# Recurrence: head 1 in the opposite partition half, and the inverse's sum made in SBUF

## The chip, the cores and the metric

The kernel runs on one core of a Trainium2 chip. The metric is the device time of one execution in microseconds (us), as the median of several runs. Engines are named as in the profile: PE is TensorE (its matrix multiplications; PEld its weight loads), DVE is VectorE, ACT is ScalarE, POOL is GpSimd, SP issues most DMAs.

## The reference

One inference step of a small hybrid model, for a prompt of 512 tokens and 8 samples of 4 tokens, 1024 channels, all in fp32. The first layer mixes time with RWKV-7 (16 heads of 64), the second with sparse attention; behind each is a mixture of experts. The change lies in the first layer's recurrence:

```python
def wkv7_scan(r, w, k, v, a, b, s0):
    def step(s, inp):
        r_t, w_t, k_t, v_t, a_t, b_t = inp
        sa = jnp.einsum('bhij,bhj->bhi', s, a_t)
        s = s * w_t[:, :, None, :] + sa[..., None] * b_t[:, :, None, :] + v_t[..., None] * k_t[:, :, None, :]
        return s, jnp.einsum('bhij,bhj->bhi', s, r_t)
...
    y, s = wkv7_scan(heads(r), decay, heads(k), heads(v), -kk, kk * a_h, s0)
```

## The kernel before

The recurrence is not run token by token. The prompt's 512 tokens are cut into 8 chunks of 64; inside a chunk the recurrence is a triangular system, whose inverse T is built from products of 64x64 matrices, and only the state goes from chunk to chunk. The 16 heads are worked on in 8 pairs; head h of a pair has its channels in partition half h. Chunk n = 2q + r, with q from 0 to 3 and r from 0 to 1, has its tokens in partition half r once they have been turned onto the partitions. So a pair has 16 units (q, h, r), and a step of the inverse is 16 matmuls of 64x64.

Four pieces of work on different pairs stand side by side in an iteration `it` of 8 stages s (`pe_rwkv`, L913; `act_rwkv`, `dve_rwkv`): preparation of pair a = it + 1, inverse of pair b = it, post of pair c = it - 1, tail of pair d = it - 2. Iteration -1 (`pe_first_pair`, L887) has only pair 0's preparation, between the products for r, k and v. Each engine goes through its instructions in the order in which they are written, and semaphores tie the engines together.

Preparation (`pe_prep_in`, `pe_first`, `pe_second`, and act and dve counterparts): two decay products (L1135, L1136), each in two halves, of which the second waits for ACT's tanh (L1375, L1376) of the first; a head sum (L1079); a block sum (L1085), which waits for DVE's L1431; in stage 3 v and the decayed kk are turned (16 transpositions, L1159), in stage 4 k and b (16, L1093); ACT copies what was turned (tokV, AV, tokk, tokb), and the grams (L1165, L1099, L1105) give U, Rb, Ak, Rk, L and Lp by masks on DVE. A transposition takes a head's 64 channels and 128 tokens (two chunks) and writes 128 partitions, so that both chunks of a q land in the halves where they belong.

Inverse (`pe_inverse`, L1200): with U strictly upper and Lp its transpose within blocks of 16, stages 0 to 2 square both (L1223, L1224), stage 0 also makes Ak times v (L1226), and stages 1 to 3 add one factor to T, as T + Lp T (L1228, the sum on DVE at L1256). All of these take operands from a half and write the same half. ACT copies U, Lp and AV back (L1243 to L1246). T's first value, U plus the identity, is made by DVE in the preparation (L1453). Stages 4 to 7 widen T from blocks of 16 to 64; they are not changed but for semaphore counts.

Post (`pe_post`, L1266): W and U of each chunk (L1277, 128 wide, same half to same half), the chunk matrices At and DB (L1285 to L1289, then DVE L1351 to L1356), RP (L1295, DVE L1359) and Y0 (L1303, L1304); `pe_chunk` (L1324) and `dve_chunk` (L1331) carry the state through the 8 chunks. `pe_sample` does the samples' tokens beside it (L1517 to L1540). L666 makes a part of the conditioning vectors.

On fp32 operands a matmul of 64 columns stands in the profile as two instructions (two passes), a transposition as one.

Of the kernel before, what the change touches and what calls it, by code (L numbers as in the profile page):

```python
# [75 lines left out]
def allocate(nc, ctx, io):  # L76
# [110 lines left out]
    B.Y0 = sb(st, "Y0", [128, NQ, 2, HD])  # L187
# [7 lines left out]
    B.UVm = B.WU[:, 0:2].rearrange("p q h k j -> p (q h k) j")  # L195
# [656 lines left out]
TILES4 = [(h, r) for h in range(2) for r in range(2)]  # L852

# [59 lines left out]
def pe_rwkv(pe, B):  # L913
# [158 lines left out]
def pe_first(pe, B, a, c, d, s):  # L1072
# [14 lines left out]
    if prep and s == 4:  # L1087
        pe.wait_ge(S("tok_ev"), 2 * a + 1)
        pe.wait_ge(S("prep_dve"), 6 * a + 6)
        for i in range(2):  # L1090
            for q in range(NQ):
                for h in range(2):
                    mm = pe.transpose(bank[5 + h][:, at(NQ * i + q)], B.BK[hs(h), i, at(q, 128)], ident[hs(h), hs(h)])  # L1093
                    if (i, q) == (1, NQ - 1):
                        mm.then_inc(S("tok_mm"), 1)
    if prep and s == 5:
        pe.wait_ge(S("gram_ev"), 3 * a + 1)
        for q, h, r in UNITS4:
            mm = pe.matmul(bank[5 + h][hs(r), at(q, 128)], B.BK[hs(h), 0, chunk(q, r)], B.AR[a % 2][hs(h), :, chunk(q, r)], start=True, stop=True)  # L1099
# [49 lines left out]
def pe_second(pe, B, a, b, c, d, s):  # L1149
# [3 lines left out]
    if prep and s == 3:  # L1153
        pe.wait_ge(S("prep_dve"), 6 * a + 4)
        pe.wait_ge(S("prep_dve"), 6 * a + 5)
        for i, src in enumerate([B.rkv[2][:, a], B.AR[a % 2][:, 0]]):
            for q in range(NQ):
                for h in range(2):
                    mm = pe.transpose(bank[5 + h][:, at(NQ * i + q)], src[hs(h), at(q, 128)], ident[hs(h), hs(h)])  # L1159
                    if (i, q) == (1, NQ - 1):  # L1160
                        mm.then_inc(S("tok_mm"), 1)
    if prep and s == 4:
        pe.wait_ge(S("tok_ev"), 2 * a + 2)
        for q, h, r in UNITS4:
# [34 lines left out]

def pe_inverse(pe, B, b, s):  # L1200
# [7 lines left out]
    else:  # L1208
        if s in (1, 2, 3):
            pe.wait_ge(S("inv_act"), 5 * b + s)  # L1210
        if s in (5, 7):
            pe.wait_ge(S("inv_act"), 5 * b + (s + 3) // 2)
        if s >= 2:
            pe.wait_ge(S("inv_dve"), 7 * b + s - 1)
    if s in (4, 6):
        for n in range(4):
            pe.transpose(bank[0][:, at(n, 128)], Tt[:, n // 2, n % 2 * 2:n % 2 * 2 + 2].rearrange("p q t -> p (q t)"), B.ident[:])
    for q, h, r in UNITS4:
        p, i = hs(r), at(h * NQ + q)
        turned, n = hs(q % 2), 2 * h + q // 2  # L1220
        if s <= 2:
            if s < 2:
                pe.matmul(bank[0][p, i], Lp[p, h, q], U[p, h, q], start=True, stop=True)  # L1223
            mm = pe.matmul(bank[2][p, i], U[p, h, q], Lp[p, h, q], start=True, stop=True)  # L1224
        if s == 0:
            mm = pe.matmul(bank[1][p, i], B.Ak[p, h, q], B.tokV[b % 2][p, q, hs(h)], start=True, stop=True)  # L1226
        if s in (1, 2, 3):
            mm = pe.matmul(bank[1][p, i], Lp[p, h, q], Tt[p, h, q], start=True, stop=True)  # L1228
        if s in (4, 6):
            mm = pe.matmul(bank[1 + r][turned, at(n)], L[p, h, q], Tt[p, h, q], start=True, stop=True)  # L1230
        if s in (5, 7):
# [5 lines left out]
def act_inverse(act, B, b, s):  # L1237
    S, bank = B.sem, B.bank
    flat = lambda t: t.rearrange("p h q t -> p (h q t)")
    if s in (0, 1, 2, 4, 6):  # L1240
        act.wait_ge(S("inv_mm"), 16 * b + 2 * s + 2)
        if s < 2:
            act.activation(flat(B.U[:]), bank[0], ACT.Copy)  # L1243
        if s == 0:
            act.activation(B.AV[b % 2][:, :, :, 1, :], bank[1].rearrange("p (h q i) -> p q h i", h=2, q=NQ), ACT.Copy)
        act.activation(flat(B.Lp[:]) if s <= 2 else B.Ti.rearrange("p n r t -> p (n r t)"), bank[2 if s <= 2 else 0], ACT.Copy).then_inc(S("inv_act"), 1)  # L1246


def dve_inverse(dve, B, b, s):
    S, bank = B.sem, B.bank  # L1250
    quad = lambda i: bank[i].rearrange("p (h q t) -> p h q t", h=2, q=NQ)
    Tt = B.Tt[b % 2]
    if s:
        dve.wait_ge(S("inv_mm"), 16 * b + 2 * s + 2)
    if s in (1, 2, 3):
        dve.tensor_tensor(Tt[:], quad(1), Tt[:], ALU.add).then_inc(S("inv_dve"), 1)  # L1256
    if s in (4, 6):
        m = B.offu[16 if s == 4 else 32]
        dve.tensor_tensor(B.X, B.ps[:, 1:3, 0:256].rearrange("p r (n t) -> p r n t", n=NQ),
                          m[:].unsqueeze(1).unsqueeze(1).to_broadcast([128, 2, NQ, CH]), ALU.mult).then_inc(S("inv_dve"), 1)  # L1260
    if s in (5, 7):
        T2 = Tt[:].rearrange("p h (n q) t -> p q (h n) t", q=2)
        dve.tensor_tensor(T2, B.ps[:, 1:3, 0:256].rearrange("p q (n t) -> p q n t", n=NQ), T2, ALU.add).then_inc(S("inv_dve"), 1)


def pe_post(pe, B, c, s):  # L1266
    S, bank = B.sem, B.bank
    x = c % 2
    if s == 0:
        pe.wait_ge(S("inv_dve"), 7 * (c + 1))  # L1270
        pe.wait_ge(S("inv_act"), 5 * c + 1)
# [3 lines left out]
        for q, h, r in UNITS4:  # L1275
            n = 2 * q + h
            mm = pe.matmul(bank[3 + n // 4][hs(r), at(n % 4, 128)], B.Tt[x][hs(r), h, q], B.AV[x][hs(r), q, h].rearrange("s k j -> s (k j)"),  # L1277
                           start=True, stop=True)
            if n == 7:
                mm.then_inc(S("post_mm"), 1)  # L1280
    if s == 1:
        pe.wait_ge(S("post_act"), 2 * c + 1)
        for q in range(NQ):
            for h, r in TILES4:
# [2306 lines left out]
```

## Time and profile before

| | us |
|---|---|
| runs shown, median (lowest to highest of 3) | 1826.5 (1822.4 to 1834.4) |
| profiled execution, span from first to last instruction | 1824.3 |
| recurrence in it (iterations 0 to 9), about | 262 to 627 |
| PE busy in the span | 1708.8 (94%) |
| DVE busy | 652.9 (36%) |
| ACT busy | 521.7 (29%) |

The profile page gives the profiled execution's span; a time of its own beside it is not shown. A busy PE is not a PE at its peak: matmuls are pipelined, their ends are modelled, and a group's busy time reaches to the modelled end of its last pass.

### The profile page before, as it was taken

What the parts mean: (1) busy time and instruction counts of PE and PEld (TensorE: products, weight loads), DVE (VectorE), ACT (ScalarE), POOL (GpSimd) and SP (SyncE); (2) the same over time, 40 slices, a digit from 0 to 9 for tenths busy, and PEclk for the clock granted to TensorE, in tenths of its full rate; (3) what the DMA queues carried; (4) which work ended last, traced back from release to release, by engine and by line L of the source; (5) the groups of instructions that cost most, each with busy time, mean ns of one, the idle gap of its engine ahead of it and who ended that gap; (6) DMA issues with size and microseconds to landing.
All of it is one profiled execution on the core that took longest, in us unless ns stands there. A gap on an engine that the chain in (4) does not pass through costs nothing.

```text
span 1824.3 us, 53901 instructions
## 1 busy us (share of the span) xinstructions
PE 1708.8 (94%) x23793; PEld 1366.5 (75%) x23793; DVE 652.9 (36%) x1688; ACT 521.7 (29%) x1337; POOL 148.4 (8%) x219
## 2 busy tenths in 40 slices
PE   5999999999998898999999999999999989999996
PEld 3877777777776576999987764687776777999984
DVE  4341115777775333111112500313886241111114
ACT  3112213333332113111112400313998131111113
POOL 2111100000000002000000100000332002000002
PEclk8999999999999998999999999998999989999998
DMA  8665846333444588999999795355000389999944
GB/s 321 205 228 202 274 122 193 108 108 109 123 115 146 161 224 330 414 416 417 418 396 231 206 240 144 120 141 138 2 2 2 102 339 354 415 415 418 418 175 176
DMA packets 195433, 413.66 MB, mean 227 GB/s; under 512 B 53702, under 2 KB 135330, under 8 KB 186722
## 3 DMA queue, kind: packets, MB, share of 16 engines
q1 hardware_dynamic: 176434, 358.08, 57.0%
q0 software_dynamic: 11040, 39.85, 6.0%
q10 hardware_dynamic: 7760, 12.79, 1.9%
q8 instruction: 160, 2.62, 0.6%
q14 instruction: 39, 0.32, 0.1%
HBM read 356.97 MB, written 57.91 MB: 227 GB/s over the span
## 4 chain that ended last, share of the span: by engine, by line
PE 43%; issue 8%; ACT 5%; DVE 3%; DMA 1%; POOL 1%; DVEq 0%; another core or an unknown queue 0%; ACTq 0%; SPq 0%; POOLq 0%
PE bank L2089 12%; PE bank L2084 6%; PE bank L2102 5%; PE bank L2108 4%; PE bank L1792 3%; PE bank L3010 3%; PE bank L3157 1%; ACT region_a L3258 1%; ACT region_a L3268 1%; POOL x_slots L1913 1%; PE bank L3121 1%; PE bank L2938 1%; PE bank L2076 1%; ACT kvtok L3258 1%; PE bank L2120 1%
## 5 line engine op out<-in xcount | busy, mean ns | idle before, releaser
L2084 PE MATMUL bank<-wg,slot_x 128*32 128x384 f32 x1056 | 119.3, 492 | 1.7 <-issue 0.9
L2089 PE MATMUL bank<-wg,slot_x 128*32 128x128 f32 x1056 | 120.8, 275 | 0.0
L2089 PE MATMUL bank<-wu,slot_x 128*32 128x128 f32 x1056 | 119.6, 273 | 0.4 <-issue 0.4
L2089 PEld LDWEIGHTS bank<-wg,slot_x 128*32 128x32 f32 x1056 | 116.2, 111 | 3.0 <-issue 0.5
L2084 PE MATMUL bank<-wu,slot_x 128*32 128x384 f32 x1056 | 118.2, 488 | 0.0
L2089 PEld LDWEIGHTS bank<-wu,slot_x 128*32 128x32 f32 x1056 | 113.5, 110 | 0.9 <-issue 0.9
L649 PE MATMUL bank<-xm,wp 128*128 128x272 f32 x480 | 113.8, 395 | 0.1
L2108 PE MATMUL bank<-wd,actT 128*32 128x256 f32 (+1 forms) x640 | 107.3, 326 | 0.0
L2102 PE MATMUL bank<-wd,actT 128*32 128x384 f32 x960 | 106.7, 486 | 0.0
L649 PEld LDWEIGHTS bank<-xm,wp 128*128 128x128 f32 x480 | 90.1, 190 | 21.2 <-issue 2.7
L2550 DVE COPY actT<-bank 128x192 f32<-128x192 f32 x30 | 10.7, 358 | 225.3 <-PE bank L2120 225.3
L2321 ACT ACTIVATE ys<-bank 128x384 f32<-128x384 f32 x32 | 15.7, 490 | 261.0 <-PE bank L2108 261.0
L2887 PE MATMUL bank<-region_a,fT 128*128 128x512 f32 x192 | 82.7, 593 | 0.0
L2108 PEld LDWEIGHTS bank<-wd,actT 128*32 128x32 f32 x640 | 70.1, 110 | 16.7
L2544 DVE TENSOR_TENSOR act<-bank,act 128x384 f32<-128x384 f32 x32 | 17.8, 558 | 156.8 <-PE bank L2089 156.8
L2887 PEld LDWEIGHTS bank<-region_a,fT 128*128 128x128 f32 x192 | 36.4, 190 | 45.7 <-issue 45.7
L1224 PE MATMUL bank<-Lp,U 64*64 64x64 f32 x768 | 63.4, 220 | 0.0
L1224 PEld LDWEIGHTS bank<-Lp,U 64*64 64x64 f32 x768 | 61.0, 136 | 0.4 <-issue 0.4
L3289 POOL TENSOR_SCALAR region_a<-region_a 128x128 f32<-128x128 f32 (+3 forms) x48 | 35.0, 728 | 320.0 <-DVE region_a L3434 320.0
L657 ACT ACTIVATE rkv<-bank 128x272 f32<-128x272 f32 x48 | 18.9, 397 | 147.0 <-PE bank L649 138.3
L649 PE MATMUL bank<-rkv,wp 128*128 128x272 f32 x256 | 60.2, 394 | 0.0
L3010 PE MATMUL bank<-fT,region_a 128*128 128x272 f32 x256 | 58.9, 393 | 0.0
(678 smaller groups left out, 3990.1 us busy)
## 6 DMA issues: line engine op xcount, KB each, us to landing
wg<-in_moe_w_gate_dram SPq DMA_DIRECT2D x22, 2048.0 KB, 17.2
wu<-in_moe_w_up_dram SPq DMA_DIRECT2D x22, 2048.0 KB, 17.4
wd<-in_moe_w_down_dram SPq DMA_DIRECT2D x22, 2048.0 KB, 17.9
xT<-in_ada_w_dram SPq DMA_DIRECT2D x40, 1024.0 KB, 5.3
w<-in_moe_w_gate_dram SPq DMA_DIRECT2D x10, 2048.0 KB, 16.9
fT<-in_moe_w_up_dram SPq DMA_DIRECT2D x10, 2048.0 KB, 16.5
gall<-in_moe_w_down_dram SPq DMA_DIRECT2D x10, 2048.0 KB, 17.6
wp<-in_rwkv_w_rkv_dram SPq DMA_DIRECT2D x24, 512.0 KB, 4.3
```

Of the source, the lines that this page charges most:

```text
L649: mm = pe.matmul(B.bank[rkv_bank(n)][:, 0:HALF], B.wp[g % WP][:, k, :], B.xm[g // KT][:, k, half(h)], start=k == 0, stop=k == KT - 1)
L657: act.activation(B.rkv[g // KT][:, g % KT, half(h)], B.bank[rkv_bank(n)][:, 0:HALF], ACT.Copy).then_inc(S("rkv_ev"), 1)
L1224: mm = pe.matmul(bank[2][p, i], U[p, h, q], Lp[p, h, q], start=True, stop=True)
L1792: mm = pe.matmul(B.bank[out_bank(q)][:, 0:HALF], w[k], x[:, k, half(h)], start=k == 0, stop=k == KT - 1)
L2084: mm = pe.matmul(ps[32 * j:32 * j + 32, 0:GW], x[:, k, 32 * j:32 * j + 32], w[:, k, 0:GW], start=k == 0, stop=k == KT - 1)
L2089: mm = pe.matmul(ps[96:128, q * 128:(q + 1) * 128], x[:, kk, 32 * q:32 * q + 32], w[:, kk, GW:FF], start=kk == 0, stop=kk == KT - 1)
L2102: mm = pe.matmul(bank[4 + b][32 * j:32 * j + 32, 0:384], act_piece(a, k, j), w[:, k, b * 384:(b + 1) * 384], start=k == 0, stop=k == 3)
L2108: mm = pe.matmul(bank[4 + b2][96:128, at:at + n], act_piece(a, k, q), w[:, k, col:col + n], start=k == 0, stop=k == 3)
L2887: mm = pe.matmul(bank[4 + n % 4], B.fT[:, k, cols(t)], B.wkv[:, k, c * 512:(c + 1) * 512], start=k == 0, stop=k == KT - 1)
L3010: mm = pe.matmul(bank[n % 8][:, 0:HALF], B.wq[j % 2][:, k, :], B.fT[:, k, half(h)], start=k == 0, stop=k == KT - 1)
L3258: act.activation(dst, src, ACT.Copy).then_inc(S("pt_ev"), 1)
L3289: return eng.tensor_scalar(v, v, B.sm[u % NSC][:, h:h + 1], B.gates[:, i, g:g + 1], ALU.mult, ALU.mult)
```

## The change

Head 1's units move to the opposite partition half: chunk (q, r) of head 1 has its tokens in half 1 - r. Where the products of stages 0 to 3 took a half to the same half, each head now takes half p to half p ^ h, so that head 0 works on the two quadrants on the diagonal of the array and head 1 on the two off it; every product swaps head 1's halves. For this v, k and b of head 1 are turned in two pieces (`pe_turned_swapped`), and post's WU and Y0 have the head ahead of the chunk.

T's sum is no longer added by DVE into PSUM's result. DVE makes Li = Lp + I in SBUF, PE makes T as Li times T, and ACT copies T back. T's first value is made in stage 0 by two accumulating products with the identity. Ak times v moves from stage 0 to stage 3, where the inverse's matmuls are written between those of Y0 (`pe_third`, `pe_rows_beside`); between its two halves PE waits for its own first half of Y0. ysq shares memory with km and kk of the preparation, for which a wait and a drain are added; no time of the text rests on these two.

```diff
+def pe_turned(pe, B, row, h, q, n, last):
+
+    mm = pe.transpose(B.bank[5 + h][:, at(n)], row[hs(h), at(q, 128)], B.ident[hs(h), hs(h)])
...
+def pe_turned_swapped(pe, B, row, q, n, last):
+
+    m0 = pe.transpose(B.bank[6][hs(0), at(n)], row[hs(1), chunk(q, 1)], B.ident[hs(1), hs(1)])
+    m1 = pe.matmul(B.bank[6][hs(1), at(n)], row[hs(1), chunk(q, 0)], B.ident[hs(1), hs(1)], start=True, stop=True)
...
         for i in range(2):
             for q in range(NQ):
-                for h in range(2):
-                    mm = pe.transpose(bank[5 + h][:, at(NQ * i + q)], B.BK[hs(h), i, at(q, 128)], ident[hs(h), hs(h)])
...
+                pe_turned(pe, B, B.BK[:, i], 0, q, NQ * i + q, (i, q) == (1, NQ - 1))
+                pe_turned_swapped(pe, B, B.BK[:, i], q, NQ * i + q, (i, q) == (1, NQ - 1))
...
+        for q in range(NQ):
+            pe_turned(pe, B, B.rkv[2][:, a], 0, q, q, False)
+            pe_turned_swapped(pe, B, B.rkv[2][:, a], q, q, False)
+        for q in range(NQ):
+            for h in range(2):
+                pe_turned(pe, B, B.AR[a % 2][:, 0], h, q, NQ + q, q == NQ - 1)
...
+            for k in range(2):
+                for r in range(2):
+                    mm = pe.matmul(bank[6][hs(r ^ k), at(2 * q + k)], B.BK[hs(1), 1, chunk(q, r)], B.AR[a % 2][hs(1), k, chunk(q, r)], start=True, stop=True)
...
+def pe_first_total(pe, B, h, q, p, first):
+    y = B.U[hs(p), h, q] if first else B.id64[hs(p)]
+    return pe.matmul(B.bank[1 + h][hs(p ^ h), at(q)], B.id64[hs(p)], y, start=first, stop=not first)
...
+def pe_total(pe, B, b, h, q, p):
+    return pe.matmul(B.bank[1 + h][hs(p ^ h), at(q)], B.Li[hs(p), h, q], B.Tt[b % 2][hs(p), h, q], start=True, stop=True)
...
+    pe_rows_beside(pe, B, b, c, 0)
+    if post:
+        pe.wait_ge(S("post_mm"), 20 * c + 14)
+    pe_rows_beside(pe, B, b, c, 1)
...
+    def upper(h, q, p):
+        return pe.matmul(bank[0][hs(p ^ h), at(NQ * h + q)], Lp[hs(p), h, q], U[hs(p), h, q], start=True, stop=True)
+
+    def lower(h, q, p):
+        return pe.matmul(bank[1 + h][hs(p ^ h), at(NQ + q)], U[hs(p), h, q], Lp[hs(p), h, q], start=True, stop=True)
+
+    if s < 3:
+        for q, p in CROSSED:
+            if s < 2:
+                mm = upper(0, q, p)
...
+            else:
+                lower(0, q, p)
+            lower(1, q, p)
+        if s > 0:
+            pe.wait_ge(S("inv_dve"), 7 * b + s)
+        for q in range(NQ):
+            for h, p in TILES4:
+                mm = pe_total(pe, B, b, h, q, p) if s else pe_first_total(pe, B, h, q, p, True)
...
+        if s < 2:
+            pe.wait_ge(S("inv_mm"), inv_count(b, s) - 4)
+            for q, p in CROSSED:
+                m0, m1 = lower(0, q, p), upper(1, q, p)
...
+    if s < 2:
+        act.activation(B.U[:].rearrange("p h q t -> p (h q t)"), B.bank[0], ACT.Copy)
+    if s < 3:
+        act.activation(B.Lp[:].rearrange("p h q t -> p h (q t)"), ps[:, 1:3, 256:512], ACT.Copy).then_inc(S("inv_act"), 1)
+    if s < 4:
+        ins = act.activation(B.Tt[b % 2][:].rearrange("p h q t -> p h (q t)"), ps[:, 1:3, 0:256], ACT.Copy)
...
-    if s in (1, 2, 3):
-        dve.tensor_tensor(Tt[:], quad(1), Tt[:], ALU.add).then_inc(S("inv_dve"), 1)
+    if s < 3:
+        dve.wait_ge(S("inv_act"), 9 * b + 2 * s + 1)
+        dve.tensor_tensor(B.Li[:].rearrange("p h q t -> p (h q) t"), B.Lp[:].rearrange("p h q t -> p (h q) t"),
+                          B.id64[:].unsqueeze(1).to_broadcast([128, 2 * NQ, CH]), ALU.add).then_inc(S("inv_dve"), 1)
...
-        dve.drain()
-        dve.tensor_tensor(n8(B.Tt[a % 2]), n8(B.U), m8(B.id64[:]), ALU.add)
```

How the turns of stages 3 and 4 stand on PE in an iteration, before (L1159 and L1093 are the turns, a last number is a repetition):

```order
L1159 MATMUL bank<-ident,rkv 128x64 x8
L1159 MATMUL bank<-ident,AR 128x64 x8
L1324 MATMUL bank<-STh,At 64x64 x2
L1217 MATMUL bank<-ident,Tt 128x128 x4
L1230 MATMUL bank<-Tt,L 64x64 x16
L1324 MATMUL bank<-STh,At 64x64 x2
L666 MATMUL bank<-xT,cact 32x256 x8
L1093 MATMUL bank<-ident,BK 128x64 x16
L1530 MATMUL bank<-ident,XAR 64x64
```

And in the changed kernel, from the last turn of v in stage 3 to the first three turns of k in stage 4 (L859 is `pe_turned`, L866 and L867 the two of `pe_turned_swapped`):

```order
L859 MATMUL bank<-ident,rkv 128x64
L866 MATMUL bank<-ident,rkv 64x64
L867 MATMUL bank<-ident,rkv 64x64
L859 MATMUL bank<-ident,AR 128x64 x8
L1432 MATMUL bank<-STh,At 64x64 x2
L1333 MATMUL bank<-ident,Tt 128x128 x4
L1338 MATMUL bank<-Tt,L 64x64 x16
L1432 MATMUL bank<-STh,At 64x64 x2
L667 MATMUL bank<-xT,cact 32x256 x8
L859 MATMUL bank<-ident,BK 128x64
L866 MATMUL bank<-ident,BK 64x64
L867 MATMUL bank<-ident,BK 64x64
```

One group of sixteen became eight groups of three; in stage 3 the first eight became four groups of three and the other eight stayed together.

On ACT, stages 1 to 4 of an iteration before (Lp and U are the inverse's copies, fT the preparation's):

```order
L1386 ACTIVATE fT<-fT,half_cols 128x544
L1243 ACTIVATE U<-bank 128x512
L1246 ACTIVATE Lp<-bank 128x512
L1389 ACTIVATE fT<-fT 128x544
L1390 ACTIVATE fT<-fT 128x544
L1391 ACTIVATE fT<-fT 128x544
L1392 ACTIVATE fac<-fT 128x8
L1393 ACTIVATE facs<-fT 128x8
L1246 ACTIVATE Lp<-bank 128x512
L1342 ACTIVATE Y<-bank 128x512
L1396 ACTIVATE tokV<-bank 128x2x4x64
```

And in the changed kernel:

```order
L1496 ACTIVATE fT<-fT,half_cols 128x544
L1351 ACTIVATE U<-bank 128x512
L1353 ACTIVATE Lp<-bank 128x512
L1355 ACTIVATE Tt<-bank 128x512
L1499 ACTIVATE fT<-fT 128x544
L1500 ACTIVATE fT<-fT 128x544
L1501 ACTIVATE fT<-fT 128x544
L1502 ACTIVATE fac<-fT 128x8
L1503 ACTIVATE facs<-fT 128x8
L1353 ACTIVATE Lp<-bank 128x512
L1355 ACTIVATE Tt<-bank 128x512 x2
L1357 ACTIVATE AV<-bank 128x2x4x64
```

T's copies stand behind those of Lp, and AV's stands in stage 3; in stage 0, ahead of these rows, U, AV and Lp became U, Lp and Tt, with the two tanh of the decay behind them as before.

## Rows read from the trace of the kernel before

**Rows 1.** The page: span, and busy time, share and instructions of each engine.

```profile
span 1824.3 us, 53901 instructions
...
PE 1708.8 (94%) x23793; PEld 1366.5 (75%) x23793; DVE 652.9 (36%) x1688; ACT 521.7 (29%) x1337; POOL 148.4 (8%) x219
```

**Rows 2.** Windows, iteration 3 and iteration 7: length, busy time by engine, clock, DMA.

```profile
386.00:429.50 43.50, 39.95 (x1052) 32.09 (x1052) 31.15 (x60) 16.24 (x32) 2.00 (x2) 1.00 0.38 113
...
560.10:596.80 36.70, 32.62 (x900) 26.34 (x899) 18.58 (x41) 8.71 (x16) 1.99 (x2) 1.00 0.40 126
```

**Rows 3.** Timeline, PE: start, time to modelled end, line, form, count [idle time].

```profile
389.63 1.96 PE L1277 MATMUL bank<-AV,Tt 64*64 64x128 f32 x32
...
404.15 1.11 PE L1228 MATMUL bank<-Tt,Lp 64*64 64x64 f32 x32
405.08 0.29 PE L1324 MATMUL bank<-STh,At 64*64 64x64 f32 x4
...
412.64 1.10 PE L1165 MATMUL bank<-AR,BK 64*64 64x128 f32 x32 [0.23 <-ACT tokb L1401]
...
425.15 0.69 PE L1314 MATMUL bank<-STh,RP 64*64 64x64 f32 x32
```

**Rows 4.** Timeline, PE, at changes of the form in iteration 3.

```profile
407.06 0.33 PE L1530 MATMUL bank<-ident,XAR 64*64 64x64 f32 x4
407.18 0.33 PE L1531 MATMUL bank<-UV,GT 64*64 64x64 f32 x4
407.44 0.47 PE L1159 MATMUL bank<-ident,rkv 64*128 64x64 f32 x8
407.74 0.41 PE L1159 MATMUL bank<-ident,AR 64*128 64x64 f32 x8
408.09 0.33 PE L1324 MATMUL bank<-STh,At 64*64 64x64 f32 x4
...
410.72 0.71 PE L1093 MATMUL bank<-ident,BK 64*128 64x64 f32 x16
...
418.35 0.46 PE L1177 MATMUL bank<-ident,yt 64*128 64x64 f32 x8
418.75 0.30 PE L1181 MATMUL bank<-ident,yt 64*64 64x32 f32 x4
418.98 0.66 PE L1217 MATMUL bank<-ident,Tt 128*128 128x128 f32 x4
```

**Rows 5.** Timeline, ACT and PE, from stage 0 of the inverse to the second decay product.

```profile
389.08 0.60 ACT L1243 ACTIVATE U<-bank 128x512 f32<-128x512 f32 x1 [2.25 <-PE bank L1226]
389.57 0.59 ACT L1245 ACTIVATE AV<-bank 128x512 f32<-128x512 f32 x1
...
390.89 0.51 ACT L1376 ACTIVATE fT<-bank,half_cols 128x272 f32<-128x272 f32 x1
...
391.53 0.49 PE L1135 MATMUL bank<-hwa,wa 64*128 64x272 f32 x1
```

**Rows 6.** Timeline, ACT, DVE and PE, stages 1 and 2.

```profile
394.81 0.84 ACT L1386 ACTIVATE fT<-fT,half_cols 128x544 f32<-128x544 f32 x1
...
396.83 0.69 DVE L1256 TENSOR_TENSOR Tt<-bank,Tt 128x512 f32<-128x512 f32 x1 [0.41 <-PE bank L1228]
398.36 0.69 DVE L1351 TENSOR_TENSOR At<-bank,id 128x512 f32<-128x512 f32 x1 [0.84 <-PE bank L1289]
...
401.98 0.72 DVE L1431 TENSOR_TENSOR fT<-bank,fT 128x544 f32<-128x544 f32 x1
...
402.75 1.19 PE L1085 MATMUL bank<-BK,blk_ones 128*128 128x272 f32 x4 [1.08 <-DVE fT L1431]
...
403.53 0.68 DVE L1359 TENSOR_TENSOR RP<-bank,AR 128x512 f32<-128x512 f32 x1
...
405.57 0.72 DVE L1438 TENSOR_TENSOR AR<-rkv,fT 128x544 f32<-128x544 f32 x1
```

**Rows 7.** Timeline, ACT: the second copy of the turned k and b.

```profile
411.99 0.59 ACT L1401 ACTIVATE tokb<-bank 128x512 f32<-128x512 f32 x1
```

More of the change, by code:

```diff
@@ L1098, in pe_first @@
         for q, h, r in UNITS4:
-            mm = pe.matmul(bank[5 + h][hs(r), at(q, 128)], B.BK[hs(h), 0, chunk(q, r)], B.AR[a % 2][hs(h), :, chunk(q, r)], start=True, stop=True)
+            mm = pe.matmul(bank[5 + h][hs(r ^ h), at(q, 128)], B.BK[hs(h), 0, chunk(q, r)], B.AR[a % 2][hs(h), :, chunk(q, r)], start=True, stop=True)
             if q == NQ - 1:
@@ L1197, in pe_second, with pe_third, pe_rows_beside, pe_values @@
             mm.then_inc(S("st_out_s_mm"), 1)
+def pe_first_total(pe, B, h, q, p, first):
[3 more added lines that the diff above has]
+    return pe.matmul(B.bank[1 + h][hs(p ^ h), at(q)], B.Li[hs(p), h, q], B.Tt[b % 2][hs(p), h, q], start=True, stop=True)
+def pe_third(pe, B, b, c):
+    S = B.sem
+    inverse, post = 0 <= b < PAIRS, 0 <= c < PAIRS
+    if post:
+        pe.wait_ge(S("post_dve"), 3 * c + 2)
+        pe_chunk(pe, B, c, 1)
+    if inverse:
+        pe.wait_ge(S("inv_act"), 9 * b + 6)
+        pe.wait_ge(S("inv_dve"), 7 * b + 3)
+    pe_rows_beside(pe, B, b, c, 0)
+    if post:
+        pe.wait_ge(S("post_mm"), 20 * c + 14)
+    pe_rows_beside(pe, B, b, c, 1)
+def pe_rows_beside(pe, B, b, c, h):
+    S = B.sem
+    inverse, post = 0 <= b < PAIRS, 0 <= c < PAIRS
+    x, g = c % 2, 1 - h
+    for q in range(NQ):
+        for p in range(2):
+            if post:
+                pe.matmul(B.bank[4][hs(p ^ h), at(NQ * h + q)], B.Rk[x][hs(p), h, q], B.tokV[x][hs(p), q, hs(h)], start=True, stop=False)
+            if inverse and q < 2:
+                pe_values(pe, B, b, g, 2 * q, p)
+            elif inverse:
+                pe_total(pe, B, b, g, 2 * q - 4, p)
+        for p in range(2):
+            if post:
+                mm = pe.matmul(B.bank[4][hs(p ^ h), at(NQ * h + q)], B.Rb[x][hs(p), h, q], B.WU[hs(p), h, q, 1], start=False, stop=True)
+                if q == NQ - 1:
+                    mm.then_inc(S("post_mm"), 1)
+            if inverse and q < 2:
+                pe_values(pe, B, b, g, 2 * q + 1, p)
+            elif inverse:
+                mm = pe_total(pe, B, b, g, 2 * q - 3, p)
+                if q == NQ - 1:
+                    mm.then_inc(S("inv_mm"), 1)
+def pe_values(pe, B, b, h, q, p):
+    return pe.matmul(B.bank[2 * h][hs(p ^ h), at(NQ + q)], B.Ak[hs(p), h, q], B.tokV[b % 2][hs(p), q, hs(h)], start=True, stop=True)
 def pe_inverse(pe, B, b, s):
@@ L1218, in pe_inverse @@
     for q, h, r in UNITS4:
-        p, i = hs(r), at(h * NQ + q)
+        p = hs(r)
         turned, n = hs(q % 2), 2 * h + q // 2
[L1221 to L1228, printed above, removed]
         if s in (4, 6):
             mm = pe.matmul(bank[1 + r][turned, at(n)], L[p, h, q], Tt[p, h, q], start=True, stop=True)
-        if s in (5, 7):
+        else:
             mm = pe.matmul(bank[1 + q % 2][p, at(n)], Ti[turned, n, r], X[turned, r, n], start=True, stop=True)
@@ L1237, in act_inverse @@
 def act_inverse(act, B, b, s):
[L1238 to L1246, printed above, removed]
+    S, ps = B.sem, B.ps
@@ L1262, in dve_inverse @@
         T2 = Tt[:].rearrange("p h (n q) t -> p q (h n) t", q=2)
[L1263 removed]
+        dve.tensor_tensor(T2, ps[:, 1:3, 0:256].rearrange("p q (n t) -> p q n t", n=NQ), T2, ALU.add).then_inc(S("inv_dve"), 1)
 def pe_post(pe, B, c, s):
@@ L1274, in pe_post @@
         pe.wait_ge(S("ada_ev"), late_vector(c) + 1)
[L1275 to L1280, printed above, removed]
+        for q, p in CROSSED:
+            for h in range(2):
+                mm = pe.matmul(bank[3 + h][hs(p ^ h), at(q, 128)], B.Tt[x][hs(p), h, q], B.AV[x][hs(p), q, h].rearrange("s k j -> s (k j)"),
+                               start=True, stop=True)
+                if q == NQ - 1:
+                    mm.then_inc(S("post_mm"), 1)
     if s == 1:
@@ L1490, in dve_tail @@
     if s == 3:
+        dve.drain()
         dve.tensor_tensor(B.ysq[:], y[:], y[:], ALU.mult)
```

129 lines of the change are left out of this document (73 added, 56 removed).

## The prediction

> **What bounds the kernel now.** I read the page first, then the recurrence iteration by iteration, then one iteration instruction by instruction. On the page TensorE (PE) is busy 94% of a span of 1824.3 us [rows 1]. The windows cut the recurrence into its iterations: each full one takes 43.5 us, with PE busy 40.0, VectorE (DVE) 31.2 and ScalarE (ACT) 16.2, at a granted clock of 1.00, the upper level of 2.4 GHz [rows 2]; there are five like the one shown, one ahead of them that lacks only the tail, and one behind them without a preparation, which takes 36.7 (the second row). PE goes through one fixed order, so what a stage costs there, or waits there, is paid in full; the experts after the recurrence start only when it has ended. The profiled span lies 2.2 us under the median of the runs shown (1826.5); I make the sum against the span and add 2.2 at the end.
>
> Two things set what a small matmul costs. The first is how many quadrants work. The 16 matmuls of L1228 (two passes each, x32) go from partition half to the same half, on two quadrants: 1.11 us, of which the last 0.22 is the run-out of one pass, so 0.93 until the next group starts, 58 ns a matmul. The 16 of L1314 use all four: 0.69, less 0.22, is 0.47, 29 ns a matmul. Likewise 16 matmuls 128 wide take 1.96 on two quadrants (L1277) and 1.10 on four (L1165) [rows 3].
>
> The second is a change of the array's form, which a row gives as rows*columns. Between groups of one form (L1530 and L1531, both 64*64) the next one starts while the one before still has about 0.2 us to run. Where the form changes (L1531 to L1159, 64*64 to 64*128, and back to L1324) the next start lies only 0.07 before the end: the array runs empty [rows 4]. Every change of form in an iteration that waits for nothing looks like this, plain matmuls and transpositions alike. What a short group costs between two changes can be read there too: L1181 (four passes, 64*64) 0.24 us from its start to that of L1217; L1177 (eight transpositions, in four pairs) 0.40; L1159's sixteen 0.65, so 0.06 a pair and 0.21 for a group of a single one.
>
> **The change part by part.** *Quadrants.* Per pair, in the order of stages: stage 0 of the inverse goes from 48 matmuls at 58 ns (2.78) to 64 at 29 (1.86), since T = I + U is now made by 32 products with the identity: -0.92. The wide group of post goes from 1.96 to 1.10: -0.86. Stage 1, 48 and 48: 2.78 to 1.39, -1.39. Stage 2, 32 and 32: -0.93. Stage 3 with post's third step goes from 48 (2.78) to 64 woven together (1.86), but a wait for PE's own first half stands between the halves: one pass's 0.22 and a slow start, 0.35 as an estimate from L1181 and L1159 (0.2 to 0.5): -0.57. Together -4.7 us of PE work.
>
> A rule of the Trainium skill (TensorEngine Tiling (Array Packing), section Restrictions and Gotchas) speaks against this part: different row tiles cannot access the same PSUM bank at once, and in the new groups both partition halves write each bank. L1228 already does so today (both halves into bank 1) and its 32 passes take 0.93 us, where one half after the other would take 1.87 at the 58 ns per pass and quadrant of L1314; the trace does not agree with the rule for writes to opposite halves of a bank, and I give it a rival below.
>
> *Turned rows.* v, k and b of head 1 are now turned in two pieces: a transposition into the lower half and a two-pass product with the identity into the upper, both 64*64, and each stands between turns of head 0, which stay 64*128. That is 4 alternations in stage 3 and 8 in stage 4. One costs 0.21 (a single transposition) plus 0.24 (as L1181) = 0.45. Stage 3: 4 x 0.45, and the eight turns left as L1177's 0.40, is 2.2 for 0.65: +1.55. Stage 4: 8 x 0.45, less 0.1 since sample's 64*64 follows without a change of form, is 3.5 for the 0.64 of L1093 (0.71 less the 0.07 overlap): +2.85. Sum +4.4 per preparation, eight times. From below: were a change of form free, an alternation would still be one pair and two passes, 0.15, and the sum +0.9. From above: if the product also waits for the transposition ahead of it, 0.2 more each, +6.8. I take 4.4, because every row at a change of form says so. Head 1's first gram is cut into narrow matmuls, but two wide passes become four narrow ones per quadrant: nothing.
>
> *ACT and DVE.* ACT copies T in stages 0 to 3 (stage 0 stays at three copies, since AV moves to stage 3), four more copies of 0.60 per pair; DVE loses T's first value and T's three sums and gains three sums of Li at the same 0.69. DVE has one addition less, and its drain, in stage 5. None of this costs by its length; it matters where PE waits for it.
>
> *What is late next.* Six iterations are alike here, so I follow one. PE's second decay product (L1135) starts at 391.53, right behind post's wide group, while ACT has finished the tanh before it at 391.40 [rows 5]. After the change PE would be free 0.92 + 0.86 earlier, at 389.75, but ACT still goes through three copies and two tanh from the end of stage 0, so its tanh ends only 0.92 earlier, 390.48: PE waits 0.85, behind it all of sample and stage 1. In stage 1 DVE's Tt sum starts at 396.83 and then sits idle 0.84 for At [rows 6]. Now Li waits for ACT's copy of Lp, behind L1386 (end 395.65, now 394.73): two copies later (0.60 each, starts 0.49 apart [rows 5]) it is 395.9, Li ends at 396.6, and At follows at 396.55 without the idle time, 1.8 earlier than 398.36. From At to L1431 DVE does not pause, so L1085, for which PE waits 1.08 today, starts 1.8 earlier, while PE's own work got 3.2 + 0.93 shorter by then: less the 0.85: it waits over 2 us instead. RP (end 404.21) is 1.8 earlier too, at 402.4; the woven stage then takes 0.12 for its chunk, 1.86 and 0.35, and ends at 404.8 against 407.06, where L1530 starts today [rows 4]. So the turns of stage 3 start 2.2 us earlier, of 4.7 saved, and DVE's L1438, for which they wait, is done (406.29 less 1.8). From there on +4.4; the gram behind still waits for ACT's tokk and tokb, which follow the turns as before [rows 7].
>
> *Sum.* Iterations with all three parts: 4.4 - 2.2 = +2.2, six times, +13.2. The first preparation, among products that have no idle time: +4.4. Iteration 0 has no post beside it, so its woven stage runs on one diagonal at a time (32 x 58 ns, 0.93 more than now), and Li waits for two copies: I keep 0.3 of the 3.2 saved before (between -0.9 and +2.3), +4.1. The iteration without preparation keeps half of 4.7, as the others do: -2.4. The last one with a post: 0.86 less 0.35, -0.5. In all +18.8: a span of 1843.1, and 1845 against the median.
>
> **The rivals.** (A) Changes of form are free inside the turns: +0.9 instead of +4.4 eight times, -28, 1817 us, not slower. For it: head 0's turns and head 1's use different row halves. Against it: L1177 to L1181 is the same pair of forms, and empties. It decides from 0.25 us per alternation downward: 12 x 0.2 less in each of 8 preparations brings the sum to zero. (B) The waits do not take the gain back: 2.8 more of the savings kept in six iterations, 2 in iteration 0, 2.3 in the one without preparation, -21, 1824. For it: DVE and ACT are busy only 72 and 37% of an iteration. Against it: from 396.8 on DVE has hardly a gap, and both chains start from PE's own results. (A) and (B) together: 1796. (C) The transposition and the product behind it empty the array between them: 2.4 eight times, 1864. For it: no row has a transposition before a plain matmul of one form; against it: what empties the array elsewhere is the form. (D) The four quadrants do not overlap, since both halves write each bank: the groups stay at 58 ns, so stage 0 costs 0.9 more than now and the woven stage 0.9, and nothing is saved: with the 0.35 and the turns some 6.6 more per full iteration and about 53 in all, 1880. By the bank rule named above this would be the outcome; L1228 speaks against it.
>
> **How the numbers follow.** The forecast (1836 to 1855) 60%, A 10%, B 13%, both 4%, C 9%, D 4%. A measurement of this kernel can tell about 1%, 18 us. Over 1844.8: a little over half of the forecast's case, with C and D, 0.48. Under 1808: both A and B, and the lower end of A, 0.09. Between: 0.43. The range 1815 to 1866 reaches from A to C and leaves out D, the joint case and little else.
>
> **What would show it.** In the changed profile the turns of stage 4 should fill about 3.5 us with a start every 0.2 us or so, and no overlap where the form changes; near 1 us would be A, near 5 C. A stage of 48 inverse matmuls should take 1.4 us; 2.8 is D. PE should wait near 0.85 us for ACT before the second decay product and over 2 us for DVE before the product that is L1085 now; if those waits stay under 1.3 together, it is B. A full iteration should take 45.7 us. It is wrong if an iteration stays at 43.5 or under.

## The result and the profile after

The changed kernel takes 1897.6 us (median of 4 runs, 1889.8 to 1904.4) where the kernel before takes 1826.5: a ratio of 1.037, 95% interval 1.033 to 1.042, so 71 us slower. The forecast was slower too, but 1845 us, and its range ended at 1866. The profiled executions differ by 65.5 us. The page of the changed kernel, to hold against [rows 1]:

```profile
span 1889.8 us, 55581 instructions
...
PE 1743.4 (92%) x24625; PEld 1375.0 (73%) x24625; DVE 649.5 (34%) x1680; ACT 537.9 (28%) x1369; POOL 148.7 (8%) x219
...
PEclk8999999999988899999999999899899999999998
...
q8 instruction: 167, 2.74, 0.6%
```

The recurrence now runs from 266.5 to 701.1 us (434.6); before, from 261.7 to 641.0 (379.3), and not to 627 as the table ahead of the prediction has it. Windows cut it up; the columns are those of [rows 2], the seventh figure is the granted clock. First iterations 2, 4 and 6, then stages 4 (behind its turns) to 7 of iterations 2 and 6 alone, which do the same work, then all that follows the recurrence:

```profile
356.18:405.28 49.10, 40.47 (x1156) 30.38 (x1155) 30.77 (x59) 18.14 (x36) 2.04 (x2) 1.00 0.37 115
...
457.60:507.16 49.56, 43.18 (x1156) 32.83 (x1155) 30.77 (x59) 18.22 (x36) 1.99 (x2) 0.93 0.33 99
...
558.64:609.81 51.17, 44.41 (x1156) 33.17 (x1155) 30.68 (x59) 18.23 (x36) 1.99 (x2) 0.90 0.33 95
...
387.11:405.28 18.17, 15.37 (x369) 10.79 (x369) 12.14 (x23) 3.91 (x9) 0.00 (x0) 1.00 0.60 201
...
587.78:609.81 22.03, 19.51 (x369) 13.61 (x369) 12.14 (x23) 3.92 (x9) 0.00 (x0) 0.77 0.50 163
...
701.10:1889.80 1188.70, 1132.53 (x13931) 919.20 (x13931) 337.47 (x1064) 342.43 (x991) 91.11 (x108) 0.97 0.72 255
```

Two things are to be seen. An iteration takes 49 to 52 us where 45.7 was forecast, and 49.1 even where the clock stayed at 1.00. And the clock no longer stays there: before, iterations 1 to 7 all had 1.00 (two of them stand in [rows 2]). With the clock at 0.77, work that takes 18.2 us takes 22.0.

The sum of the prediction against the two profiled executions (after less before, us; the turns are cut out by the first start of theirs and the first start behind them):

| | forecast | measured |
|---|---|---|
| first preparation, ahead of the recurrence | +4.4 | +4.8 |
| iteration 0 | +4.1 | +3.4 |
| iterations 1 to 6: turns (2.22 and 3.52 us, were 0.64 each) | +26.4 | +26.9 |
| iterations 1 to 6: stages 0 to 3 up to the turns | -13.2 | +2.0 |
| iterations 1 to 6: behind the turns of stage 4 | 0 | +12.6 |
| iterations 7 to 9 | -2.9 | +10.4 |
| behind the recurrence | 0 | +5.4 |
| together | +18.8 | +65.5 |

PE's waits over the recurrence show where the gain of stages 0 to 3 went (waited for, us in all, times, longest):

```profile
PE bank L1110 <- DVE fT L1541: 10.1, 7, 2.0
...
PE bank L1406 <- issue: 5.3, 4, 1.6
...
PE bank L1404 <- issue: 4.1, 3, 1.6
...
PE bank L1235 <- issue: 3.3, 5, 1.3
...
PE bank L1412 <- issue: 2.6, 5, 0.7
PE bank L1302 <- issue: 2.5, 3, 1.4
```

"Issue" is time in which PE waits for nothing that the profile shows; with the smaller such rows it comes to 21.3 us, where the same view of the kernel before has 1.2 in all. These holes stand in the middle of groups that hold no wait; 16.3 us of them lie in stages 0 to 3 of iterations 1 to 6, 1.9 to 3.7 in each. The timeline of PE and DVE in iteration 4 shows one and what it does; the rows before are [rows 6]:

```profile
467.20 0.33 PE L1406 MATMUL bank<-WU,tokb 64*64 64x64 f32 x3
468.79 0.27 PE L1406 MATMUL bank<-WU,tokb 64*64 64x64 f32 x2 [1.27 <-issue]
...
469.54 0.69 DVE L1459 TENSOR_TENSOR At<-bank,id 128x512 f32<-128x512 f32 x1 [1.18 <-PE bank L1406]
...
473.92 1.29 PE L1110 MATMUL bank<-BK,blk_ones 128*128 128x272 f32 x4 [1.33 <-DVE fT L1541]
```

PE stops for 1.27 us within L1406, so DVE sits idle 1.18 us for it ahead of At, and with At comes later the chain to L1541 on which PE's block sum waits. That sum starts 16.3 us into the iteration; before it was 16.9 (402.75 in [rows 6], in an iteration that starts at 385.86), and the forecast had it 1.8 earlier.

### The profile page after: what moved, and what is told of

Same layout as the page of the kernel before. It is cut to its first block, busy times and chain, and to the rows that moved or that the text cites. A ratio compares the mean times of both kernels' runs of the same rounds, so it can differ in the third digit from the quotient of the medians.

```text
span 1889.8 us, 55581 instructions
## 1 busy us (share of the span) xinstructions
PE 1743.4 (92%) x24625; PEld 1375.0 (73%) x24625; DVE 649.5 (34%) x1680; ACT 537.9 (28%) x1369; POOL 148.7 (8%) x219
## 4 chain that ended last, share of the span: by engine, by line
PE 44%; issue 7%; ACT 4%; DVE 3%; DMA 1%; DVEq 0%; POOL 0%; ACTq 0%; SPq 0%
PE bank L2198 12%; PE bank L2193 6%; PE bank L2211 5%; PE bank L2217 4%; PE bank L1901 3%; PE bank L3119 3%; PE bank L3266 1%; PE bank L2309 1%; ACT region_a L3367 1%; PE bank L3230 1%; PE bank L2164 1%; ACT region_a L3377 1%; PE bank L3178 1%; PE bank L3047 1%; PE bank L2185 1%
## 5 line engine op out<-in xcount | busy, mean ns | idle before, releaser
L650 PEld LDWEIGHTS bank<-xm,wp 128*128 128x128 f32 x480 | 90.1, 190 | 21.6 <-issue 2.5
L2996 PEld LDWEIGHTS bank<-region_a,fT 128*128 128x128 f32 x192 | 36.4, 190 | 45.7 <-issue 45.7
L667 PE MATMUL bank<-xT,cact 128*32 128x256 f32 x768 | 58.2, 426 | 4.3 <-DMA xT<-in_kv_ada_w_dram 4.3
L2193 PE MATMUL bank<-w,slot_x 128*32 128x384 f32 x480 | 55.0, 498 | 4.4 <-issue 4.4
## 6 DMA issues: line engine op xcount, KB each, us to landing
fT<-in_moe_w_up_dram SPq DMA_DIRECT2D x10, 2048.0 KB, 16.3
```

What stands on the lines that cost most here:

```text
L650: mm = pe.matmul(B.bank[rkv_bank(n)][:, 0:HALF], B.wp[g % WP][:, k, :], B.xm[g // KT][:, k, half(h)], start=k == 0, stop=k == KT - 1)
L667: mm = pe.matmul(bank[32 * q:32 * q + 32, 0:256], B.cact[:, at, :], weights[:, k, q * 256:(q + 1) * 256], start=at == 0, stop=at == KT - 1)
L2193: mm = pe.matmul(ps[32 * j:32 * j + 32, 0:GW], x[:, k, 32 * j:32 * j + 32], w[:, k, 0:GW], start=k == 0, stop=k == KT - 1)
L2996: mm = pe.matmul(bank[4 + n % 4], B.fT[:, k, cols(t)], B.wkv[:, k, c * 512:(c + 1) * 512], start=k == 0, stop=k == KT - 1)
```

## The experiments

**The rate of PE's instructions, by itself.** In the kernel before, three blocks of products into places that nobody reads, at the start of the recurrence:

```diff
     pe.wait_ge(S("rkv_ev"), 56)
+    pe_four_quadrants(pe, B, 512)
+    pe_four_quadrants_wide(pe, B, 256)
+    pe_two_quadrants(pe, B, 256)
```

> The kernel before, with three blocks of products added at the start of the recurrence, into places that nobody reads: 512 of 64 columns on four quadrants, 256 of 128 columns on four quadrants, 256 of 64 columns on two. Theory of the instruction supply (PE's instructions come in packets of 256, never less than about 3.4 us apart, and a pass takes two): the first block's 1024 passes start fast (15 ns each) for some hundred passes and then take 26 to 28 ns each with holes, about 26 us in all; the second 27 to 28 ns a pass (14 us), the third 29 (15 us), both without holes. Rival (the rate of L1314, 15 ns a pass, can be kept up, and the holes in the changed kernel have another cause): the first block takes 15 us without holes.

The one run took 1894.0 us. The first block (L916) on PE's timeline:

```profile
261.70 3.36 PE L916 MATMUL bank<-id,ident 64*64 64x64 f32 x210 [0.27 <-ACT rkv L657]
265.99 2.10 PE L916 MATMUL bank<-id,ident 64*64 64x64 f32 x128 [0.94 <-issue]
269.73 2.10 PE L916 MATMUL bank<-id,ident 64*64 64x64 f32 x128 [1.64 <-issue]
273.74 2.10 PE L916 MATMUL bank<-id,ident 64*64 64x64 f32 x128 [1.92 <-issue]
```

After 210 passes come bursts of exactly 128 (a pass is two instructions, a weight load and a matmul, so 256 instructions), each at 14.8 ns a pass, behind holes of 0.94, then 1.64 or 1.92 us. PE's instruction queue fetches packets of 16,384 bytes; their starts here are 263.7, 267.1, 271.3, 275.0, 279.1, 282.8 us, one for each of the first six bursts, 1.3 to 1.6 us from a packet's end to the burst's start. So a burst costs 3.74 or 4.01 us, 29 to 31 ns a pass, and the block 28.2 us for 1024 passes. The wide block kept 27.3 ns a pass once the clock was up, that on two quadrants 29.3, both without holes: they ask for no more than the packets bring. The rival, that 15 ns a pass can be kept up, fell. In the changed kernel, each hole of 0.2 us or more inside a group that held no wait stands at the same place in PE's instructions, counted in 256s (at 193 or 194 by the trace's count), and ends 1.2 to 1.7 us behind a packet's end; and the 18,631 instructions of PE in its recurrence are 72.8 times 256, and 73 packets start in that time.

**The turns alone.** The kernel before, with head 1's v, k and b in two pieces:

```diff
-                for h in range(2):
-                    mm = pe.transpose(bank[5 + h][:, at(NQ * i + q)], B.BK[hs(h), i, at(q, 128)], ident[hs(h), hs(h)])
+                pe_turned(pe, B, B.BK[:, i], 0, q, NQ * i + q, (i, q) == (1, NQ - 1))
+                pe_turned_split(pe, B, B.BK[:, i], q, NQ * i + q, (i, q) == (1, NQ - 1))
```

> The kernel before, with head 1's v, k and b turned in two pieces (a transposition into the lower half, a product with the identity into the upper), alternating with head 0's turns as in the change, but not swapped; nothing else is changed. Theory of the prediction (an alternation costs 0.45 us, 12 per preparation, all on PE's path): +4.4 us per preparation, +35, about 1862 us, with PE at the upper clock throughout. Theory of the clock (a stage in which the array stands empty is followed by a stretch at the lower level): the same +35 and up to 1 us more per iteration for the gram behind stage 4's turns, 1866 to 1872, with lower windows that the kernel before does not have. Rival (the change's loss is not in the turns): 1830 to 1840.

1875.7 us, ratio 1.026 (1.024 to 1.028): 49 us more, above both theories. Iterations 4 and 6 of this kernel, and what lies behind the turns in the second of them:

```profile
462.64:511.86 49.22, 45.40 (x1076) 36.25 (x1076) 31.26 (x60) 16.27 (x32) 1.99 (x2) 0.97 0.33 99
...
562.25:614.54 52.29, 48.86 (x1077) 38.05 (x1076) 31.27 (x60) 16.28 (x32) 1.99 (x2) 0.90 0.32 94
...
592.47:614.54 22.07, 19.54 (x354) 13.63 (x353) 12.84 (x24) 3.92 (x9) 0.00 (x0) 0.77 0.49 164
```

The turns take the same 2.22 and 3.52 us as in the changed kernel, 4.45 more per preparation. Each full iteration now has the lower level of 1.2 GHz in it, and in all five of them some of it begins within 2 us of the end of stage 4's turns; the segment behind them takes 19.4 to 22.1 us for 18.0. So the turns cost their own time, 36 us in 8 preparations, and the clock's behind them, 12 us in iterations 1 to 6, of the 51 us between the profiled executions.

**The turns sorted.** The changed kernel, all transpositions of a stage first, then all products with the identity:

```diff
-                pe_turned_swapped(pe, B, B.BK[:, i], q, NQ * i + q, (i, q) == (1, NQ - 1))
+                pe_swapped_lower(pe, B, B.BK[:, i], q, NQ * i + q, (i, q) == (1, NQ - 1))
+        for i in range(2):
+            for q in range(NQ):
+                pe_swapped_upper(pe, B, B.BK[:, i], q, NQ * i + q, (i, q) == (1, NQ - 1))
```

> The changed kernel, with the turns of a stage sorted: all transpositions first, then all products with the identity. Theory of the prediction (each passage from a transposition to a plain product or back empties the array): stage 3's turns go from 2.2 to about 1.2 us, stage 4's from 3.4 to about 1.4, so 3 us less per preparation, 24 in all, about 1873 us. Theory of the clock: if the emptied array is what lets the clock fall, the lower windows behind stage 4's turns go as well and it comes to 1850 to 1865. Rival (what empties the array is each change of the form, 64*128 to 64*64, between transpositions too): the lower-half transpositions still alternate with head 0's, stage 4 stays above 2.5 us and the whole at 1885 or more.

1850.6 us, 1.014 (1.011 to 1.017): 47 us less than the changed kernel, of which the turns themselves (1.15 and 1.62 us now) give 3.0 in each of 8 preparations, 24. The profiled executions lie 40 us apart, and 13 of the 16 that are left there are the clock's: in iterations 2 to 6 the segment behind the turns is back at 18.1 to 18.2 us, and over iterations 1 to 6 it takes 104.7 us for 117.6. Iteration 5 of the sorted kernel, behind its turns:

```profile
510.58:528.71 18.13, 15.32 (x371) 10.73 (x367) 12.14 (x23) 3.93 (x9) 0.24 (x1) 1.00 0.70 229
```

That the alternating turns bring the lower level is thus shown from both sides; that it is the emptied array in them which does, and nothing else in their order, is not. What empties the array can be read from the two timelines. Changed kernel, stage 4 (L859 and L866 are transpositions, L867 a product):

```profile
484.28 0.27 PE L859 MATMUL bank<-ident,BK 64*128 64x64 f32 x1
484.29 0.24 PE L866 MATMUL bank<-ident,BK 64*64 64x64 f32 x1
484.49 0.33 PE L867 MATMUL bank<-ident,BK 64*64 64x64 f32 x2
484.74 0.27 PE L859 MATMUL bank<-ident,BK 64*128 64x64 f32 x1
```

Sorted, the same transpositions:

```profile
509.07 0.22 PE L859 MATMUL bank<-ident,BK 64*128 64x64 f32 x1
509.10 0.22 PE L866 MATMUL bank<-ident,BK 64*64 64x64 f32 x1
509.14 0.22 PE L859 MATMUL bank<-ident,BK 64*128 64x64 f32 x1
509.16 0.22 PE L866 MATMUL bank<-ident,BK 64*64 64x64 f32 x1
```

64*128 and 64*64 transpositions start 0.02 to 0.04 us apart: that change of form does not empty the array. Between L866 and L867, both 64*64, the second starts 0.20 later: there it empties. Between transpositions and products it is thus the passage from one kind to the other that counts. The Trainium skill (TensorEngine Tiling (Array Packing), Key Properties) says that a change of tiling mode drains the engine; for transpositions of 64*128 and 64*64 these rows differ from it.

**The old turns in the changed kernel.** One transposition per q for head 1, as before:

```diff
-                pe_turned_swapped(pe, B, B.BK[:, i], q, NQ * i + q, (i, q) == (1, NQ - 1))
+                pe_turned(pe, B, B.BK[:, i], 1, q, NQ * i + q, (i, q) == (1, NQ - 1))
```

> The changed kernel, with head 1's v, k and b turned by one transposition each as before; its halves are then not swapped, so the output is not the reference's, but every engine does the same other work. By the prediction's own sum (quadrants and waits without the turns) it would be 1843 less 35, about 1810 us, faster than before. Theory of the clock and of the instruction supply: the holes in stages 0 to 3 stay (about 1.5 to 2.5 us per iteration more than the sum allows), and the waits still let the clock fall in some iterations: 1830 to 1850. If nearly all of the unexplained 50 us hangs on the turns: below 1820, with no lower window in the recurrence.

The halves of head 1 are then not swapped, so this kernel's outputs are not the reference's. It takes 1883.5 us, but other outputs send other tokens to the experts: behind the recurrence this kernel takes 1233.0 us for 1183.3, so only the recurrence can be read. It takes 389.1 us, 9.8 more than before, where the sum without turns asked for 16 less. Stages 0 to 3 up to the turns, in iterations 4 and 5:

```profile
430.00:449.90 19.90, 16.18 (x673) 13.50 (x672) 14.53 (x29) 11.11 (x22) 0.00 (x0) 1.00 0.17 32
472.10:495.00 22.90, 18.81 (x675) 15.48 (x674) 15.29 (x30) 11.11 (x22) 0.00 (x0) 0.85 0.15 28
```

At the upper level they gain 1.7 us on the same stretch of the kernel before (21.6), with 1.5 us of holes in them; at a clock of 0.85 they lose 1.4 (21.5).

**Fewer instructions.** On top of the sorted turns, U plus I made by VectorE and moved by 16 products:

```diff
-    y = B.U[hs(p), h, q] if first else B.id64[hs(p)]
-    return pe.matmul(B.bank[1 + h][hs(p ^ h), at(q)], B.id64[hs(p)], y, start=first, stop=not first)
+    return pe.matmul(B.bank[1 + h][hs(p ^ h), at(q)], B.id64[hs(p)], B.Tt[b % 2][hs(p), h, q], start=True, stop=True)
```

> The changed kernel with sorted turns, and T's first value made as U plus the identity by VectorE in the preparation (as in the kernel before) and only moved by 16 products, where it was the sum of 32: 32 passes, so 64 of PE's instructions, fewer per pair; one VectorE addition more per pair. Theory of the instruction supply (stages 0 to 3 go at the pace of the packets, about 30 ns a pass): 1.0 us less per iteration, 7 or 8 us in all against the sorted turns alone, about 1843 us. Rival (ScalarE's and VectorE's answers set the pace of stages 0 to 3, the holes only fill time that PE would wait anyway): no change, 1848 to 1852.

1842.2 us, 1.007 (1.005 to 1.010): 8.4 less than the sorted turns alone, as the pace of the packets has it. In iterations 5 and 6, which run at the upper level throughout in both kernels, it is 1.4 and 2.3 us. The rival, that the holes only fill time in which PE would wait anyway, fell.

**Fillers in the waits.** Products of 128x128 that nobody reads, ahead of two waits; first on the sorted turns, then with the 16 first products as well:

```diff
+            pe_fill(pe, B, 7, 5)
         pe.wait_ge(S("prep_act"), 4 * a + 1)
...
+            pe_fill(pe, B, 0, 8)
         pe.wait_ge(S("prep_dve"), 6 * a + 3)
```

> The changed kernel with sorted turns, and products of 128x128 that nobody reads put ahead of two waits: five ahead of the second decay product (which waits 0.83 us for ScalarE there), eight ahead of the block sum (which waits 0.75 to 2 us for VectorE). Theory of the clock (PE's waits and holes in stages 0 to 2 let it fall to the lower level at 12 to 18 us into an iteration): these lower windows go, and the iterations that had one come down to the 44.5 us of those that had none; 6 to 10 us less than the sorted turns alone, 1840 to 1845. Rival (the lower windows have another cause): they stay, and the fillers cost nothing or up to 3 us: 1848 to 1856.

> The last two together. If both theories hold, 14 to 18 us less than the sorted turns alone: 1832 to 1837, still not faster than the kernel before, since the sorted turns cost 1 us per preparation more than the old ones and the supply leaves little of the quadrants' gain. If it comes out under 1822, the supply's floor was set too high.

1846.4 us (1.010, 1.008 to 1.013), and 1830.8 us (1.0027, 1.0009 to 1.0045). In the second, the recurrence runs at the upper level in iterations 0 to 6, and takes 384.6 us. By the medians that is 4 and 11 us less than without fillers; the 4 are hardly clear of noise, a little short of the theory, and the second time lies just under the expected range. But of the 8 us between the profiled executions of the second pair, 5 lie behind the recurrence and only 1.4 in it: without a lower stretch, its iterations 2 to 6 still take 43.3 to 45.4 us, as the fillers take longer (1.3 and 1.9 us) than most of the waits that they fill. So the fillers go with an upper clock, and what that is worth by itself stays open. Two more, both with the 16 first products: the one with few wide fillers, the other with the first gram written behind the inverse's stage 5 as well:

> The kernel with sorted turns and 16 first products, with the fillers of the two waits made of few instructions: one product of 128x512 ahead of the second decay product (0.43 us at PE's pace, for a wait of 0.83), two ahead of the block sum (0.85 us, for 1.0 to 2.0): 3 products for 13. Theory (the clock falls over PE's waits, and the packets make each filler instruction cost): the lower windows stay away as with the 13 fillers, and the iterations come to the 42.5 to 43.0 us of those that had none with 16 first products and no fillers; 1818 to 1826 us. Rival (the fillers' own time and the changes of form around them cost what the clock gives): 1828 to 1834.

> The same, with the first gram of stage 4 (which waits 0.82 us for ScalarE's copy of the turned rows since the turns are sorted) written behind the inverse's stage 5, which waits for nothing there. If that wait stands on PE's path, 0.6 us less in each iteration with a preparation, 4 us in all, 1814 to 1822; if VectorE's masks behind the gram then make the second gram late by as much, no change.

1839.2 us (1.0056, 1.0035 to 1.0077) and 1837.9 (1.0055, 1.0035 to 1.0075). The times expected of both fell: wide fillers are no better than 13 small ones. A wide one is two passes and holds PE for 1.06 us where 0.43 was reckoned, longer than the wait of 0.83 ahead of which it stands. Moving the gram changed nothing that the runs can tell: PE's waits for the turned rows went from 5.9 to 2.6 us in all, but the second gram then waits 3.2 us for DVE's mask, which was the other outcome named for it. In the profile of the first, PE stands still for 3.36 us in iteration 2, for a packet that started 8.2 us after the one before it, and the clock is low at its end; why the packet was late was not tried. No version beat the kernel before.

**Fillers in the changed kernel as it is.**

> The changed kernel as it is, its turns unsorted, with the three wide fillers alone. Theory of two sources for the clock's fall (the waits of stages 0 to 2, and the turns of stage 4): the lower windows at 14 to 18 us into an iteration go, those at 29 to 32 us stay; 4 to 10 us less, 1888 to 1893. Rival (one source, the turns alone): nothing changes, 1896 to 1902.

1882.2 us, 1.028 (1.026 to 1.031): 15 less, more than expected. Lower stretches that begin 28 to 32 us into an iteration stand in all of iterations 0 to 7; of those at 14 to 18 us the three that were there are gone, but two others begin at 14 us, and the profiled recurrence (434.5 us) is as long as without fillers. So this run does not settle how much of the clock's fall in stages 0 to 3 is the waits' doing.

**The sum alone.** The kernel before with T as Li times T, copied by ACT, in the old halves:

```diff
-            mm = pe.matmul(bank[1][p, i], Lp[p, h, q], Tt[p, h, q], start=True, stop=True)
+            mm = pe.matmul(bank[1][p, i], B.Li[p, h, q], Tt[p, h, q], start=True, stop=True)
```

> The kernel before with the sum alone changed: VectorE makes Li = Lp + I in SBUF, PE makes T as Li times T, ScalarE copies T back; halves, turns, T's first value and Ak times v stay as they were. By the prediction this has no term of its own on PE's path (it waits there for VectorE's chain from At on, which starts from PE's own products): 1822 to 1832 us. Rival (the sum's way over ScalarE is late for the next stage): PE waits before stages 2 and 3 of the inverse, 0.3 us or more in each of 8 pairs, 1832 to 1850.

1832.4 us, 1.0024 (1.0009 to 1.0039): at the upper end of the first, where the rival's range begins. But PE waits for Li in one iteration alone (0.8 and 0.4 us, in iteration 7), not in each pair, so the rival fell. Two iterations:

```profile
387.89:431.60 43.71, 40.07 (x1052) 32.15 (x1051) 31.19 (x60) 17.86 (x35) 2.00 (x2) 1.00 0.37 112
431.60:477.02 45.42, 41.47 (x1052) 33.20 (x1051) 31.18 (x60) 17.86 (x35) 1.99 (x2) 0.96 0.36 108
```

The sum itself costs 0.2 us an iteration; where the clock is 0.96, 1.7 more for the same instructions.

## Why the prediction was wrong

*The turns* were sized right: 2.2 and 3.5 us were forecast, 2.22 and 3.52 measured. Their reason was half wrong, and the size in part luck. The forecast let the array empty where the form changes, on the way from head 0's transposition to head 1's and from head 1's product back to head 0. The first of these does not empty it (0.02 to 0.04 us apart when sorted), as rival A had it for both; but the passage from head 1's transposition to its product does (0.20 us), as rival C had it. One stands in for the other, an alternation has two as forecast, and the prices of both rivals fell.

*The quadrants* work as forecast where they get instructions: the 64 passes of the first totals take 0.94 us (L1231), post's wide group 1.10 for 1.96 [rows 3]; and behind it PE waits for ACT's tanh, 0.83 us where 0.85 was forecast, in the iterations in which nothing held it up before (iteration 3, PE):

```profile
407.97 1.10 PE L1394 MATMUL bank<-AV,Tt 64*64 64x128 f32 x32
409.91 0.49 PE L1158 MATMUL bank<-hwa,wa 64*128 64x272 f32 x1 [0.83 <-ACT fT L1484]
```

Rival D, and with it the reading of the bank rule on which it stood, fell.

*The step that failed first* is "the turns of stage 3 start 2.2 us earlier, of 4.7 saved". It took the 29 ns a matmul of a short group [rows 3] as a rate that PE can keep, and put the supply of instructions at nothing. The changed stages 0 to 3 have 672 passes for 608. At 3.74 to 4.01 us per 128 (the first block above) 672 take 19.6 to 21.1 us, and the forecast of 19.3 lay under that; it is no floor, as some passes are fetched ahead (the first 210 of that block). Iterations 2, 5 and 6, whose stages 0 to 3 had the upper level throughout, took 22.6, 21.0 and 20.7, and the kernel before 21.5, at 35 ns a pass. Iteration 6, first the kernel before, then the changed one, up to the turns:

```profile
516.38:537.86 21.48, 20.54 (x609) 18.50 (x609) 14.21 (x28) 10.19 (x20) 0.00 (x0) 1.00 0.16 30
...
558.64:579.33 20.69, 16.46 (x675) 13.63 (x674) 14.55 (x29) 11.12 (x22) 0.00 (x0) 1.00 0.17 32
```

Holes make 2.1 us of this 20.69, and less them all three iterations lie under 19.3. The waits were not what took the gain: PE's wait for DVE, forecast at over 2 us, came to 0.8 to 2.0, and with that for ACT to 0.8 to 2.9 in an iteration. Over the six iterations 13.2 us were to be gained and 2.0 were lost; the holes that stand against this gap of 15.2 are 16.3. (Rival B reckoned with 2.8 us an iteration where 4.7 less 2.2 leaves 2.5; nothing hangs on it.) The Trainium skill (Runtime: NRT & Kernel Launch, Instruction fetch mechanics) says that instructions come in 16 KiB blocks of 256, which the bursts agree with, and that the fetch is hidden because instructions are dispatched more slowly than blocks arrive, which the 21.3 us of holes do not.

*The step that was missing* is the clock: behind the turns the forecast has only "From there on +4.4". The sum took every duration from rows at 1.00 [rows 2] and asked of each edit only what it costs by itself. The turns, and PE's stops in stages 0 to 3, are in most iterations followed by stretches at the lower level; iteration 2 had both and stayed at 1.00. Behind stage 4's turns that was 12.6 us in six iterations, shown by the turns alone (which bring it) and the sorted turns (which take it away). In stages 0 to 3 the old turns show what it costs, 19.9 against 22.9 us; that PE's stops are its reason there is argued from the fillers and not shown.

*Iterations 7 to 9* (+10.4) run at a clock of 0.85 in the first of them, with holes, and 3.1 us of wait for a load where the kernel before had 1.0; they were not taken apart further. Nor was the +5.4 behind the recurrence, where PE executes the same number of instructions at 0.97 instead of 0.98; in the runs with the reference's outputs this part took 1180 to 1189 us.

## What to carry to other kernels

Count PE's instructions per stage beside its columns: small matmuls on four quadrants outrun their own instruction packets as soon as a dense stretch is longer than what is already fetched, and wider matmuls, or fewer, then help where more quadrants do not. Sort transpositions and plain products into blocks. And when an edit makes PE stop or run empty, price the stages behind it at the lower clock too: behind the turns of stage 4 that was 12.6 us, where the whole loss was forecast at 18.8.

## What was not expected of the hardware

- PE's instruction packets (16,384 bytes, 256 instructions) were never less than 3.37 us apart in either kernel; demand above that shows as holes of 0.2 to 1.6 us inside the changed kernel's groups, put down to "issue".
- fp32 transpositions of 64*128 and 64*64 overlap (a start every 0.02 to 0.04 us); a transposition and a product of one form, 64*64, do not (0.20 us).
- 1.2 GHz shows in single groups: behind PE's wait at 489.2 us (L1189, L1194) the gram's sets of six passes start every 0.21 us, in the sorted kernel at 2.4 GHz every 0.11.
